# Order of three pieces of work at the edges of a two-stage transformer kernel: key transposes, reader-less products, half rows

## The diff under test

- In the list of steps `turn_k` 3 moves from ahead of `conv_in` 3 to behind it.
- TensorE runs 20 products of 128x128 matrices ahead of its first real step, into a PSUM place that the first job of that place overwrites; they wait only for the constants.
- For tile 0 the wait for the low part of a weight, and for the low part of x, moves from ahead of the three products to ahead of the product that reads it.
- The load of `gain1` is issued by ScalarE's queue and not as the first of SyncE's.
- The rows of slots 125, 126 and 127 are gathered as half rows (before: slot 127 alone): the three first halves, then the three second halves, each with a semaphore of its own.
- TensorE runs 6 products without a reader ahead of the sum of slot 124 and 14 ahead of that of slot 125.
- ScalarE issues the store of its own half of the output; SyncE issues the other half.

```diff
+WARM_SLOTS = {PIECES * SLOTS - 4: 6, PIECES * SLOTS - 3: 14}
+SPLIT_ROWS = 3
+WARM_UP = 20
@@ prologue
-    steps += [("conv_in", 2), ("turn_k", 3), ("taps", 3), ("conv_in", 3), ("taps", 4), ("conv_in", 4)]
+    steps += [("conv_in", 2), ("taps", 3), ("conv_in", 3), ("turn_k", 3), ("taps", 4), ("conv_in", 4)]
@@ sync
-            sp.dma_start(gain1[:], a["norm1_g"]).then_inc(gain1_loaded, 16)
@@
             for s in range(PIECES):
-                for i in range(2):
-                    half = slice(i * HALF, (i + 1) * HALF)
-                    sp.wait_ge(out_kept[i], s + 1)
-                    sp.dma_start(out[s * T:(s + 1) * T, half], out_sb[i * T:(i + 1) * T, :]).then_inc(stored, 16)
+                sp.wait_ge(out_kept[1], s + 1)
+                sp.dma_start(out[s * T:(s + 1) * T, HALF:], out_sb[T:P, :]).then_inc(stored, 16)
@@ gpsimd
+            def half_row(i, half, landed):
+                buffer, _ = rows_at(PIECES * SLOTS - SPLIT_ROWS + i)
+                pool.indirect_dma_start(rows[buffer][:, half * D:(half + 1) * D], None, table.rearrange("n (h d) -> (n h) d", h=2),
+                                        bass.IndirectOffsetOnAxis(ap=last_halves[:, half, i:i + 1], axis=0)).then_inc(landed, 16)
@@ gather(g)
-                if g == PIECES * SLOTS - 1:
+                split = g - PIECES * SLOTS + SPLIT_ROWS
+                if split >= 0:
                     pool.wait_ge(halves_ready, 1)
-                    half_rows = table.rearrange("n (h d) -> (n h) d", h=2)
-                    for half, landed in enumerate((gathered[buffer], last_gathered)):
-                        pool.indirect_dma_start(rows[buffer][:, half * D:(half + 1) * D], None, half_rows,
-                                                bass.IndirectOffsetOnAxis(ap=last_halves[:, half:half + 1], axis=0)).then_inc(landed, 16)
+                    half_row(split, 0, gathered[buffer])
+                    if split == SPLIT_ROWS - 1:
+                        for i in range(SPLIT_ROWS):
+                            half_row(i, 1, last_gathered[i])
@@ tensor, project
                 if (kind, n) == ("key", 0) and k % (KT // 2) == 0:
-                    pe.wait_ge(x_first_lo, 1 + k // (KT // 2))
+                    pe.wait_ge(x_first_hi, 1 + k // (KT // 2))
...
-                if n == 0:
-                    pe.wait_ge(w_lo_ready, c * KT + k + 1)
                 for i, (x_part, w_part) in enumerate(((upper, w_hi), (upper, w_lo), (lower, w_hi))):
+                    if n == 0 and i < 2:
+                        pe.wait_ge((w_hi_ready, w_lo_ready)[i], c * KT + k + 1)
+                    if (kind, n) == ("key", 0) and k % (KT // 2) == 0 and i == 2:
+                        pe.wait_ge(x_first_lo, 1 + k // (KT // 2))
@@ tensor
+            def keep_warm(g):
+                if g not in WARM_SLOTS:
+                    return
+                pe.wait_ge(drained["T"][0], TURNS_DONE)
+                for i in range(WARM_SLOTS[g]):
+                    pe.matmul(ps["T"][0][:, 0:P], ident[:], ident[:], start=True, stop=True)
+
             def expert_sum(g):
+                keep_warm(g)
                 pe.wait_ge(diag_ready, g + 1)
-                if g == PIECES * SLOTS - 1:
-                    pe.wait_ge(last_gathered, 16)
+                if g >= PIECES * SLOTS - SPLIT_ROWS:
+                    pe.wait_ge(last_gathered[g - PIECES * SLOTS + SPLIT_ROWS], 16)
...
+            pe.wait_ge(made, 6)
+            for i in range(WARM_UP):
+                pe.matmul(ps["T"][0][:, 0:P], ones[:], ones[:], start=True, stop=True)
@@ scalar
+            act.dma_start(gain1[:], a["norm1_g"]).then_inc(gain1_loaded, 16)
@@ end(s)
                 act.activation(out_sb[0:T], sum_place(s, 0), ACT.Copy).then_inc(out_kept[0], 1)
+                act.wait_ge(out_kept[0], s + 1)
+                act.dma_start(out[s * T:(s + 1) * T, 0:HALF], out_sb[0:T, :]).then_inc(stored, 16)
```

More of the change, by code:

```diff
@@ L230 @@
 JOBS = psum_jobs()
+TURNS_DONE = 1 + max(turn for w, i, turn in JOBS.values() if w == "T" and i == 0)
 def rows_at(g):
@@ L353, in build @@
     expert = mem.sb("expert", [P, PIECES * SLOTS], U32)
-    last_halves = mem.sb("last_halves", [P, 2], U32)
+    last_halves = mem.sb("last_halves", [P, 2, SPLIT_ROWS], U32)
     gate, act_in = mem.sb("gate", [P, PIECES * SLOTS]), mem.sb("act_in", [P, SLOTS])
@@ L432, in build @@
         gathered = [sem(f"gathered{i}") for i in range(RING + FIRST)]
-        last_gathered, halves_ready = sem("last_gathered"), sem("halves_ready")
+        halves_ready = sem("halves_ready")
+        last_gathered = [sem(f"last_gathered{i}") for i in range(SPLIT_ROWS)]
         dotted, gate_ready, diag_ready, summed = sem("dotted"), sem("gate_ready"), sem("diag_ready"), sem("summed")
@@ L1377, in choose @@
                         dve.wait_ge(expert_ready, i + 1)
-                        then(dve.tensor_scalar(last_halves[:, 0:1], expert[:, PIECES * SLOTS - 1:], 1, None, ALU.logical_shift_left))
-                        dve.tensor_scalar(last_halves[:, 1:2], last_halves[:, 0:1], 1, None, ALU.bitwise_or).then_inc(halves_ready, 1)
+                        then(dve.tensor_scalar(last_halves[:, 0], expert[:, PIECES * SLOTS - SPLIT_ROWS:], 1, None, ALU.logical_shift_left))
+                        dve.tensor_scalar(last_halves[:, 1], last_halves[:, 0], 1, None, ALU.bitwise_or).then_inc(halves_ready, 1)
                     dve.tensor_scalar(gate[:, slots], sel[:], sel[:, 0:1], None, ALU.subtract).then_inc(exp_asked, 1)
```

## The computation

```python
x = x + hybrid_mixer(rmsnorm(x, norm1_g), w_in, ...)      # attention, two convolution branches, w_out
x = x + peer(rmsnorm(x, norm2_g), wq, keys, u_tab, v_tab)

def peer(h, wq, keys, u_tab, v_tab):                      # per token, 8 heads x 16 experts
    q   = (h @ wq).reshape(T, 8, 2, 128)
    sub = einsum("thcd,hcnd->thcn", q, keys)              # scores against 128 keys, twice
    sel_s, eid = best 16 of the sums of pairs of the best 16 of each     # eid in 0..16383
    g   = softmax(sel_s)
    act = gelu(einsum("thkd,td->thk", u_tab[eid], h))     # a row of 1024 from u_tab for each expert
    return einsum("thk,thkd->td", g * act, v_tab[eid])    # and a row of 1024 from v_tab
```

## Baseline

| what | value |
|---|---|
| median of 3 runs | 586.78 us |
| time of the profiled execution | 587.18 us |
| span of the slowest core in it (core 6) | 585.1 us |
| spans of the other cores | 578.6 to 583.8 us |
| granted TensorE clock, mean of the span, core 6 | 0.769 |
| TensorE busy / VectorE busy / ScalarE busy | 74% / 56% / 37% |
| DMA: gathers / other queue, share of 16 engines' span | 68.2% / 21.0% |
| DMA rate in most slices from 146 us to 570 us | 328 to 346 GB/s |
| the gathered rows in the chain that ended last | 34% of the span |
| `w_conv` loads, issue to landing, all five (median) | 7.2 us |
| the one `w_conv` load issued between 70 and 100 us | 5.8 us |
| granted clock, 10.3 to 80.4 us / 560 to 570 us / 570 to 577.5 us / 577.5 us to the end | 1.00 / 0.54 / 0.68 / 0.50 |

### Profiler output for the unedited kernel

One profiled execution on the slowest core, in us unless ns is written; L12 is line 12 of the kernel. 1 busy time (PEld: TensorE's weight loads), 2 busy tenths in 40 slices (PEclk: granted clock), 3 DMA queues, 4 the chain that ended last, 5 costly groups with the idle time before them and its releaser, 6 DMA issues.

```text
span 585.1 us, 5583 instructions; the slowest of 8 cores (578.6 to 585.1 us)
## 1 busy us (share of the span) xinstructions
PE 430.3 (74%) x1726; PEld 201.3 (34%) x1730; DVE 327.9 (56%) x801; ACT 216.2 (37%) x554; POOL 166.2 (28%) x166
## 2 busy tenths in 40 slices
PE   2999989989985688869877747656766666565664
PEld 2889678747742234425222202101211210000010
DVE  3886594624563645861865484476457447543343
ACT  4543124323151446663352324324324222422222
POOL 3022110112432123342434333333333332233310
PEclk9999989999999587777886667666855865656555
DMA  7999647450999999999999999999999999999994
GB/s 219 323 343 291 172 124 246 145 125 7 277 328 343 346 337 334 298 341 330 334 329 343 339 335 339 337 331 340 337 340 334 334 345 333 335 343 336 332 342 139
DMA packets 26573, 172.76 MB, mean 295 GB/s; under 512 B 3120, under 2 KB 3248, under 8 KB 8496
## 3 DMA queue, kind: packets, MB, share of 16 engines
q0 software_dynamic: 18576, 134.23, 68.2%
q1 hardware_dynamic: 7968, 38.18, 21.0%
HBM read 171.87 MB, written 0.52 MB: 295 GB/s over the span
## 4 chain that ended last, share of the span: by engine, by line
DMA 40%; PE 34%; DVE 14%; ACT 5%; issue 4%; another core or an unknown queue 2%; POOL 1%; SPq 0%; DVEq 0%; ACTq 0%; POOLq 0%
DMA rows<-in_table,expert 34%; PE out_ps L727 11%; DVE rows L1390 7%; PE out_ps L862 6%; PE turn_ps L695 4%; PE wide_ps L727 4%; DMA wq_pair<-in_wq 2%; DMA wq_late<-in_wq 2%; PE turn_ps L824 2%; PE wide_ps L747 1%; DMA w_kv<-in_w_kv 1%; PE wide_ps L703 1%; ACT act_out L1046 1%; PE turn_ps L764 1%
## 5 line engine op out<-in xcount | busy, mean ns | idle before, releaser
L862 PE MATMUL out_ps<-rows,diag 128*64 128x512 f32 x512 | 201.0, 884 | 121.6 <-ACT diag L1049 120.3
L1390 DVE CUSTOM_DVE_ANT_0 rows<-rows,h 128x1024 f32<-128x1024 f32 x128 | 155.6, 1225 | 126.3 <-DMA rows<-in_table,expert 125.1
L642 POOL DMA_INDIRECT rows<-in_table,expert x127 | 135.6, 1068 | 276.5 <-PE out_ps L862 253.1
L862 PEld LDWEIGHTS out_ps<-rows,diag 128*64 128x64 f32 x512 | 34.6, 176 | 255.5 <-ACT diag L1049 244.0
L1044 ACT ACTIVATE act_out<-act_in 128x1 f32<-128x1 f32 x128 | 25.8, 202 | 223.0 <-DVE act_in L1390 222.9
L1049 ACT ACTIVATE diag<-ident_dup,act_out 128x64 f32<-128x64 f32 x128 | 44.5, 348 | 4.2
L1046 ACT ACTIVATE act_out<-act_out,gate 128x1 f32<-128x1 f32 x128 | 37.7, 294 | 4.2
L647 POOL TENSOR_TENSOR group_r<-group_r,minus_half 128x8 f32<-128x8 f32 x11 | 19.3, 1752 | 67.5 <-DVE group_r L1185 67.4
L824 PE MATMUL turn_ps<-wq_pair,h2T 128*64 128x256 f32 x160 | 21.9, 419 | 4.0 <-DMA wq_pair<-in_wq 3.2
L727 PE MATMUL out_ps<-w_hi,x_hi 128*128 128x512 f32 x40 | 17.2, 430 | 10.4 <-DVE w_kv_lo L1252 10.4
L695 PE MATMUL turn_ps<-own,w_conv 128*128 128x188 f32 (+2 forms) x160 | 23.4, 309 | 0.1
(11 more groups left out here) (209 smaller groups left out, 585.6 us busy)
## 6 DMA issues: line engine op xcount, KB each, us to landing
wq_pair<-in_wq SPq DMA_DIRECT2D x3, 2048.0 KB, 14.3
w_conv<-in_w_conv SPq DMA_DIRECT2D x5, 1024.0 KB, 7.2
w_kv<-in_w_kv SPq DMA_DIRECT2D x8, 512.0 KB, 11.9
x_tok<-in_x_tok SPq DMA_DIRECT2D x8, 512.0 KB, 12.7
w_out<-in_w_out SPq DMA_DIRECT2D x2, 2048.0 KB, 11.1
wq_late<-in_wq SPq DMA_DIRECT2D x2, 2048.0 KB, 14.4
w_q<-in_w_q SPq DMA_DIRECT2D x1, 2048.0 KB, 17.2
rows<-in_table,expert POOLq DMA_INDIRECT x127, 19.9
```

Of the source, the lines that this page charges most:

```text
L642: pool.indirect_dma_start(rows[buffer][:], None, table, bass.IndirectOffsetOnAxis(ap=expert[:, g:g + 1], axis=0)).then_inc(gathered[buffer ...
L862: last = pe.matmul(sum_place(g // SLOTS, half), diag[g % DIAGS][:], rows[rows_at(g)[0]][:, D + half * HALF:D + (half + 1) * HALF], start=F ...
L1390: dve.tensor_tensor_reduce(out=row[:, 0:D], in0=row[:, 0:D], in1=h2[g // SLOTS][:], scale=1.0, scalar=0.0, op0=ALU.mult, op1=ALU.add, accu ...
```

## On the chip

New time over old: 0.9984, so close to no change.

The changed kernel took 585.62 us, the median of 42 runs (before: 586.76 us, also 42). The ratio is 0.9984, with a 95% interval of 0.9977 to 0.999: 0.16% or 0.9 us less. The forecast was 5.3 us less, with a range that ended at 585.0 us. So the kernel is faster, but by less than 0.2%, and the time lies outside the range. (Some executions are 1 to 3% longer because the cores of a die are granted a lower clock; all means and medians here leave them out, and where few executions are left their number is given.)

The account below looks back on a forecast made before the run. Gathers' bytes were taken to bound the kernel between 146 and 570 us, unchanged. Savings of 2.1 + 1.9 + 2.0 + 0.5 = 6.5 us, less about 1.2 us, gave 5.3 us: 581.5 us, range 579.3 to 585.0 us.

Parts of the forecast that it names:

- a faster first tile: Start: with twenty products ahead the real ones begin fast, and tile 1 starts at 13.9 us instead of 15.8 us; 2.1 us less.
- the moved transposes: Key tile 3: the fourth convolution projection fills 2.85 us of TensorE idling, less a wait for the fifth weights; 1.9 us less.
- the tail: After the last bytes: only slot 127's sum follows, at the fast level, about 2 us; stores side by side, 0.5 us.
- 1.2 us of allowance: Prologue: about 1.2 us given back because VectorE's taps and norms stand close behind TensorE.
- what the prologue saves should pass through: Ahead of the gathers: time saved there reaches the end, since buffers come free by TensorE's progress.
- the wait for the fifth weights: Convolution projections: weights issued at 80.39 us land 5.8 us later, at 86.2 us, after TensorE would arrive.
- TensorE's arrival: At the fifth convolution projection: TensorE would arrive at 85.2 us, ahead of its weights at 86.2 us.
- one sum at the high clock behind the last bytes: Tail: only slot 127's sum follows the last bytes, at the fast level (one took 1.08 us); about 2 us less.
- The two stores side by side: End of the tail: the two stores' issues, 1.11 us in all, run side by side; 0.5 us less.
- the reversal that it feared: Late products run slow and delay three sums, half rows stretch the gathers, VectorE loses the prologue's gain: about 589 us; slower 0.05.

## Review

### Why the prediction was wrong

The forecast was 5.3 us less: 2.1 us from a faster first tile, 1.9 us from the moved transposes, 2.5 us from the tail, less 1.2 us of allowance. Measured were 0.9 us less (ratio 0.9984, 0.9977 to 0.999), and 1.9 us less on a second chip.

**The main cause: at each of three places a saving of TensorE was counted as a saving of the kernel, though something else stood right behind it.** At the start it was the key norm, at the convolutions a load of weights, in the tail the products without a reader themselves. In the traces the three parts bring -0.1, 1.3 and 0.8 us, means over the cores, instead of 2.1, 1.9 and 2.5 us. That is 2.0 us instead of 6.5 us.

**The step that failed first: "what the prologue saves should pass through" (2.1 us, measured 0 at the next point where it could show).** With 20 products without a reader ahead of them the first products followed each other every 0.23 us on core 7, where they had taken 0.455 us each on core 6 before: they did what they were put there for. (The profile's granted clock reads 1.00 in both kernels there, so only the pace shows it.) But the first tile took them less far than forecast: TensorE stood ready for key tile 0's transposes 1.0 us earlier (31.81 and 30.81 us, means over the cores), not 2.1 us. And these transposes need the key norm, which hangs on the last value weights (landed at 23.6 us on core 7), their split, two squares of token rows on VectorE and GpSimd's root. The transposes began at 32.11 us before and 32.24 us after, and TensorE waited for the norm a mean of 1.4 us (1.9 us on core 7), where it had waited 0.3 us before. The latest core of the kernel before had no wait at that place because TensorE and this chain arrived together: a trace without a wait doesn't say how much slack there is. With the start put back, beside the changed kernel on one chip, the transposes began at 32.75 us in both. The time of that run was 0.85 us longer (0.0 to 1.7) and the mean of its cores 1.2 us (0.7 to 1.7), which this account doesn't explain, and the start alone in the kernel before gave one execution that can be compared and no answer. So the forecast's 2.1 us are out, and whether the start gives up to about 1 us in some other way stays open.

**The moved transposes: right in kind, too large (1.9 us, measured 1.3 us as a mean, and nothing on cores 1 and 7, of which core 7 ended last).** With the transposes put back the stretch from the first product with `w_q` to the first group mean took 33.89 us instead of 32.69 us, so the move is what shortens it. The forecast foresaw the wait for the fifth weights, and its landing of 5.8 us after the issue is close to the mean of the eight cores, 5.9 us. The term that it had wrong is TensorE's arrival: 4.8 us after the issue, where it came 4.0 us after it on every core. So the wait was 1.9 us and not 1.0 us. The rest adds up: 2.85 us of idle time filled, less this 1.9 us, less 0.6 us that TensorE now waits for VectorE's taps (the allowance for VectorE was 1.2 us), and 0.9 us won because the clock stays high more often. The landing isn't the same on all cores, either. The two cores of a pair share a memory, and in each of the four pairs the load that was issued second took longer to land: 4.8 us on core 0 and 7.1 us on core 1, 4.8 us on core 6 and 6.7 us on core 7, and in the kernel before already 6.9 us on core 0 and 4.8 us on core 1, where core 1 was ahead. Loads to landing, changed kernel, core 1 between 78 and 92 us:

```profile
w_out<-in_w_out SPq DMA_DIRECT2D x1, 2048.0 KB, 14.1
w_conv<-in_w_conv SPq DMA_DIRECT2D x1, 1024.0 KB, 7.1
```

and core 0:

```profile
w_out<-in_w_out SPq DMA_DIRECT2D x1, 2048.0 KB, 11.0
...
w_conv<-in_w_conv SPq DMA_DIRECT2D x1, 1024.0 KB, 4.8
```

(The Trainium skill, page "HBM Reference", section "Specifications (TRN2)", says that a pair of cores shares the bandwidth of its memory; these rows and the anticorrelated spans agree.) On cores 1 and 7 the new wait of 3.14 and 2.77 us also let the clock fall, to a mean of 0.69, and the projection behind it took 5.45 and 5.51 us instead of 3.84 us. On cores 3 and 4 a wait of 2.73 and 2.62 us did not. The stretch of cores 1 and 7 was 34.49 and 34.15 us, against 34.02 and 34.20 us before the change. The forecast overlooked the clock on both sides: the old idle time had lowered it as well on all cores but one (0.82 granted behind it on core 6), so the move wins this back where no new wait comes.

**The tail: right in kind, a third of the size (2.5 us, measured 0.8 us).** The forecast had one sum at the high clock behind the last bytes. The halves did let the last dot product end earlier, 23.9 us after the issue of slot 125's gather instead of 25.9 us. But three sums, not one, stood behind the 14 products without a reader, since these kept TensorE until 25.5 us. Without the late products the sums began at 23.8 us and took 5.3 us at the low clock, instead of 2.9 us. The clock wins 2.4 us, the delay costs 1.8 us, 0.65 us net in the tail, and the time without these products (584.96 us, five executions, not side by side) was no longer than with them. The two stores side by side brought 0.1 us instead of 0.5 us: from the copies to the end it took 3.71 us instead of 3.84 us. Why the second store's issue had cost so little is not shown. With the whole tail put back the time was 0.4 us longer (-0.2 to 1.0), the tail itself 0.95 us.

**The last step: cores aren't the metric.** On the second chip the mean of the cores fell by 2.5 us and the time by 1.9 us. Of two neighbours the earlier gained 3.2 us and the later 1.9 us. A third place for the fifth weights shortened the stretch to 32.05 us on every core and brought the first gather 0.6 us forward, and the time stayed (0.3 us more, -0.6 to 1.2). That the shared memory hands the gain to the core that is ahead fits all of this, but it was not isolated by a run of its own. Nor was it found why, of the 2.0 us in the traces' parts, 0.9 us arrived on the first chip and 1.9 us on the other.

The direction was forecast rightly, and the reversal that it feared (slower, 589 us) didn't come; half of its mechanism, late products that hold up three sums, did.

### What to carry to other kernels

Before a saving on one engine is counted, follow the next product back along its other inputs: if that chain arrives within a microsecond or two, the saving ends there. Read a landing time from the core of a pair that comes second, and remember that a wait can cost twice on TensorE, once as idle time and once as low clock behind it. Work out TensorE's arrival from the pace that it will have after the change. Products that only hold up the clock should end when the data land, not after.

### What the runs showed of the hardware that was not expected

- Behind an idle time of 2.77 us on TensorE the next 32 instructions took 5.51 us instead of 3.84 us (granted clock 0.69 instead of 1.00). Behind 2.73 us on another core of the same execution they took 3.84 us. With the third place for weights, a wait of 2.05 us was followed by products 0.43 us apart on one core, and a wait of 2.04 us by products 0.23 us apart on another. So in this range the length of one wait doesn't tell whether the clock falls.
- In the kernel before the first twelve products took 0.455 us each and later ones 0.227 us, while the profile's granted clock reads 1.00 over both.
- Neighbouring cores' spans are anticorrelated (-0.66 to -0.77 over 42 executions), 4.2 us apart in the mean; a change won 3.2 us on the earlier and 1.9 us on the later one.
- The same kernel took 585.6 us on one chip and 591.1 us on another; the prologues were within 1 us of each other (slot 0's gather at 142.4 and 143.3 us), and nearly all of the rest lay in the stage of gathers.
